# A third bank for the latent products, residual rows loaded at once, an output stage in halves, and earlier branch weights

### What does this kernel compute?

```python
u = rmsnorm(h, pre_norm_g[l])
proj = u @ w_in[l]
(cq, ckv, k_pe_raw, z_mla, fq, fk, fv, f_logit, z_fox, gate_a, gate_b) = jnp.split(proj, split_idx, axis=-1)
...
y_mla = (o_mla * jax.nn.silu(z_mla)) @ w_br_mla[l]
...
y_fox = (o_fox * jax.nn.silu(z_fox)) @ w_br_fox[l]
mixed = (jax.nn.sigmoid(gate_a) * y_mla + jax.nn.sigmoid(gate_b) * y_fox) @ w_out[l]
h = h + rmsnorm(mixed, post_norm_g[l])
```

### What was edited?

- Latent products go round three banks, the third in `ST[0]`; the rotary rows (`kpe`) move to the bank in `ST[1]` that the rotary tables (`cs`) use, and the tables are turned four at a time, in four turns of the loop.
- The 16 residual row blocks have a buffer each: three as before, 13 in `uT`, loaded when the last branch product is done; all loads stand ahead of the first store in SyncE's program.
- In the output stage VectorE scales in two halves and adds the residual to the second one, GpSimd adds it to the first. The sum of squares of the last tile is taken in two halves.
- The first two groups of branch weights are requested when the last pair's projections have ended.

```diff
+CS_TURNS = (5, 7, 12, 16)
...
-    XR = [view(OGAf, 20480 + i * 4096, [128, D], F32) for i in range(3)]
+    uT_flat = uT[:, :, :].rearrange("p c t -> p (c t)")
+    XR = [view(OGAf, 20480 + i * 4096, [128, D], F32) for i in range(3)] + [view(uT_flat, i * 4096, [128, D], F32) for i in range(13)]
...
+    LB = [PJP[:, 0, :], PJP[:, 1, :], ST[0][:, 1, :]]
...
-            if 4 <= i < 20:
-                k = i - 4
+            if i in CS_TURNS:
+                k = CS_TURNS.index(i)
...
-                te.transpose(out=ST[1][:, 1, 0:128], in_=CSO[:, k, :], identity=ident_f[:, :]).then_inc(*pe_done.up(("cs", k)))
+                for j in range(4):
+                    t = te.transpose(out=ST[1][:, 1, j * 128:(j + 1) * 128], in_=CSO[:, 4 * k + j, :], identity=ident_f[:, :])
+                t.then_inc(*pe_done.up(("cs", k)))
     def tensor_latent(blk):
...
-        if blk >= 2:
-            qt.wait_ge(dve_done, ("lat", blk - 2))
-            qt.wait_ge(act_done, ("ks", blk - 2))
+        if blk >= 3:
+            qt.wait_ge(dve_done, ("lat", blk - 3))
+            qt.wait_ge(act_done, ("ks", blk - 3))
...
     def scalar_output():
...
+            if m == 15:
+                for hh, event in enumerate(("half mix", ("mix", 15))):
+                    qa.wait_ge(pe_done, event)
+                    ae.activation(out=sqj2[:, hh * 512:(hh + 1) * 512], in_=YO[3][:, hh, :], func=AF.Square,
+                                  accum_out=stat[:, 15 * 8 + 4 * hh:15 * 8 + 4 * hh + 1]).then_inc(*act_done.up(("osq", 15) if hh else "half osq"))
+                continue
...
     def vector_output():
...
-                ve.scalar_tensor_tensor(out=RES[g].rearrange("p (a b) -> p a b", a=2), in0=YO[m % 4][:, :, :], scalar=stat[:, m * 8 + 2:m * 8 + 3],
-                                        in1=gpost_b.rearrange("p (a b) -> p a b", a=2), op0=ALU.mult, op1=ALU.mult).then_inc(*dve_done.up(("res", m)))
+                for hh in range(2):
+                    half = slice(hh * 512, (hh + 1) * 512)
+                    ve.scalar_tensor_tensor(out=RES[g][:, half], in0=YO[m % 4][:, hh, :], scalar=stat[:, m * 8 + 2:m * 8 + 3], in1=gpost_b[:, half],
+                                            op0=ALU.mult, op1=ALU.mult).then_inc(*dve_done.up(("res", m) if hh else ("half res", m)))
+                qv.wait_ge(dve_done, ("res", m))
+                qv.wait_ge(xr_in[m], m)
+                ve.tensor_tensor(out=RES[g][:, 512:1024], in0=RES[g][:, 512:1024], in1=XR[m][:, 512:1024], op=ALU.add).then_inc(*dve_done.up(("out", m)))
...
     def pool_next_weights(p, turn):
...
+        elif not p.mla and used == max(proj_end[x, False, 7] for x in "kvqz"):
+            pool_branch_weights(0, 0)
+            pool_branch_weights(0, 1)
...
     def pool_branches():
-        pool_branch_weights(0, 0)
-        pool_branch_weights(0, 1)
...
     def pool_output():
...
-                ge.tensor_tensor(out=RES[g][:, :], in0=RES[g][:, :], in1=XR[g][:, :], op=ALU.add).then_inc(*pool_done.up(("out", m)))
+                ge.tensor_tensor(out=RES[g][:, 0:512], in0=RES[g][:, 0:512], in1=XR[m][:, 0:512], op=ALU.add).then_inc(*pool_done.up(("out", m)))
...
     def sync_program():
...
+        for m in range(3):
+            load_residual(m)
+        qs.wait_ge(pe_done, ("branch", 63))
+        for m in range(3, 16):
+            load_residual(m)
+        for m in range(16):
+            qs.wait_ge(dve_done, ("out", m))
+            qs.wait_ge(pool_done, ("out", m))
+            se.dma_start(out=outd_b[m, :, :], in_=RES[m % 3][:, :]).then_inc(*out_done[m % 3].up(m, 16))
```

More of the change, by code:

```diff
@@ L397, in build_program @@
     gpost_in = signal("gpost_in")
-    xr_in = [signal("xr_in%d" % i) for i in range(3)]
+    xr_in = [signal("xr_in%d" % i) for i in range(16)]
     out_done = [signal("out_done%d" % i) for i in range(3)]
@@ L458, in tensor_preamble @@
         qt.wait_ge(consts_made, "all")
-        freed.update({0: (dve_done, ("lat", NB - 1)), 1: (dve_done, ("lat", NB - 2)), 2: (dve_done, ("ut", NB - 1)), 3: (dve_done, ("ut", NB - 2))})
+        freed.update({0: (dve_done, ("lat", NB - 3)), 1: (dve_done, ("lat", NB - 2)), 2: (dve_done, ("ut", NB - 1)), 3: (dve_done, ("ut", NB - 2))})
         for i in range(NB + 10):
@@ L490, in tensor_preamble @@
                         qt.wait_ge(dve_done, ("kpe", k - 1))
+                    qt.wait_ge(dve_done, ("cs", sum(turn < i for turn in CS_TURNS) - 1))
                     for j in range(nb):
-                        t = te.transpose(out=ST[0][0:32, 1, :].bitcast(BF16)[:, j * 128:(j + 1) * 128], in_=KPR[k % 2][:, j, :], identity=ident_bf[:, :])
+                        t = te.transpose(out=ST[1][0:32, 1, :].bitcast(BF16)[:, j * 128:(j + 1) * 128], in_=KPR[k % 2][:, j, :], identity=ident_bf[:, :])
                     t.then_inc(*pe_done.up(("kpe", k)))
-            if 4 <= i < 20:
-                k = i - 4
+            if i in CS_TURNS:
+                k = CS_TURNS.index(i)
                 qt.wait_ge(act_done, ("table", 1))
@@ L498, in tensor_preamble @@
                     qt.wait_ge(dve_done, ("cs", k - 1))
-                te.transpose(out=ST[1][:, 1, 0:128], in_=CSO[:, k, :], identity=ident_f[:, :]).then_inc(*pe_done.up(("cs", k)))
+                runs = [n for n, (b0, nb) in enumerate(KPE_RUNS) if b0 + nb + 5 < i]
+                if runs:
+                    qt.wait_ge(dve_done, ("kpe", runs[-1]))
+                for j in range(4):
+                    t = te.transpose(out=ST[1][:, 1, j * 128:(j + 1) * 128], in_=CSO[:, 4 * k + j, :], identity=ident_f[:, :])
+                t.then_inc(*pe_done.up(("cs", k)))
     def tensor_latent(blk):
-        pj = blk % 2
         qt.wait_ge(wl_in, "all")
         qt.wait_ge(dve_done, ("ut", blk))
-        if blk >= 2:
-            qt.wait_ge(dve_done, ("lat", blk - 2))
-            qt.wait_ge(act_done, ("ks", blk - 2))
+        if blk >= 3:
+            qt.wait_ge(dve_done, ("lat", blk - 3))
+            qt.wait_ge(act_done, ("ks", blk - 3))
         first = 0 if own(blk) else 256
         for c in range(8):
-            t = te.matmul(PJX[pj][:, first:432], lhsT=uT[:, c, blk * 128:(blk + 1) * 128], rhs=WL[:, c, first:432], start=(c == 0), stop=(c == 7))
+            t = te.matmul(LB[blk % 3][:, first:432], lhsT=uT[:, c, blk * 128:(blk + 1) * 128], rhs=WL[:, c, first:432], start=(c == 0), stop=(c == 7))
         t.then_inc(*pe_done.up(("lat", blk)))
@@ L657, in tensor_output @@
                     t = te.matmul(YO[g][:, hh, :], lhsT=MT[:, c, m * 128:(m + 1) * 128], rhs=WO[:, c, hh * 512:(hh + 1) * 512], start=(c == 0), stop=(c == 7))
+                if m == 15 and hh == 0:
+                    t.then_inc(*pe_done.up("half mix"))
             t.then_inc(*pe_done.up(("mix", m)))
@@ L698, in scalar_preamble @@
                 s0 = blk * 8 + 3
-                L = PJX[blk % 2]
+                L = LB[blk % 3]
                 qa.wait_ge(pe_done, ("lat", blk))
@@ L749, in scalar_output @@
         for m in range(16):
-            qa.wait_ge(pe_done, ("mix", m))
             if m:
                 qa.wait_ge(act_done, ("osq", m - 1))
+            if m == 15:
[4 more added lines that the diff above has]
+                continue
+            qa.wait_ge(pe_done, ("mix", m))
             ae.activation(out=sqj2.rearrange("p (a b) -> p a b", a=2), in_=YO[m % 4][:, :, :], func=AF.Square,
@@ L824, in vector_preamble @@
                     rows = K0E[0][64:96, b0 * 128:(b0 + nb) * 128] if b0 < NB0 else K1[0][64:96, (b0 - NB0) * 128:(b0 - NB0 + nb) * 128]
-                    vector_copy(rows, ST[0][0:32, 1, :].bitcast(BF16)[:, 0:nb * 128], ("kpe", k))
-            if 5 <= i < 21:
-                k = i - 5
+                    vector_copy(rows, ST[1][0:32, 1, :].bitcast(BF16)[:, 0:nb * 128], ("kpe", k))
+            if i - 1 in CS_TURNS:
+                k = CS_TURNS.index(i - 1)
                 qv.wait_ge(pe_done, ("cs", k))
-                vector_copy(CSN[:, k * 128:(k + 1) * 128], ST[1][:, 1, 0:128], ("cs", k))
+                vector_copy(CSN[:, k * 512:(k + 1) * 512], ST[1][:, 1, :], ("cs", k))
             if i == 4:
@@ L994, in vector_output @@
                 qv.wait_ge(act_done, ("osq", i))
+                if i == 15:
+                    ve.tensor_tensor(out=stat[:, 120:121], in0=stat[:, 120:121], in1=stat[:, 124:125], op=ALU.add).then_inc(*dve_done.up("sums"))
+                    qv.wait_ge(dve_done, "sums")
                 ve.tensor_scalar(out=stat[:, i * 8 + 1:i * 8 + 2], in0=stat[:, i * 8:i * 8 + 1], scalar1=1.0 / D, scalar2=0.25 * RMS_EPS, op0=ALU.mult, op1=ALU.add).then_inc(*dve_done.up(("ms", i)))
@@ L1165, in pool_output @@
                 g = m % 3
-                qg.wait_ge(dve_done, ("res", m))
-                qg.wait_ge(xr_in[g], m)
-                ge.tensor_tensor(out=RES[g][:, :], in0=RES[g][:, :], in1=XR[g][:, :], op=ALU.add).then_inc(*pool_done.up(("out", m)))
+                qg.wait_ge(dve_done, ("half res", m))
+                qg.wait_ge(xr_in[m], m)
```

(3 more changed lines are left out.)

### What does the profiler show before the change?

How to read it: one execution, slowest core, us unless ns; L and a number is a source line. 1 busy time by engine, 2 the same in 40 slices (tenths; PEclk the granted TensorE clock), 3 DMA queues, 4 the chain that set the end, 5 groups by cost and what they waited for, 6 DMA issues and landing times.

```text
span 2046.5 us, 35124 instructions; the slowest of 8 cores (2037.5 to 2046.5 us)
## 1 busy us (share of the span) xinstructions
PE 1888.2 (92%) x11585; PEld 972.5 (48%) x11787; DVE 943.1 (46%) x1645; ACT 1344.1 (66%) x1825; POOL 368.5 (18%) x441
## 2 busy tenths in 40 slices
PE   4669899999999999999999999999999999799997
PEld 2434444444444444555555555555655554344443
DVE  7866556555646556343434433443434342122223
ACT  4647688888888888767676767677676768211122
POOL 5741010111101111001110101010101000102447
PEclk9979999999999999999999999999999999899999
DMA  6610010000000000001010101010000100325218
GB/s 190 178 46 10 4 23 1 10 1 10 4 8 10 1 11 1 12 3 22 3 22 3 22 3 22 3 17 8 7 16 9 16 3 1 58 35 98 40 28 288
DMA packets 26735, 63.79 MB, mean 31 GB/s; under 512 B 3584, under 2 KB 8000, under 8 KB 26496
## 3 DMA queue, kind: packets, MB, share of 16 engines
q0 software_dynamic: 14896, 23.43, 7.5%
q1 hardware_dynamic: 11664, 38.09, 5.9%
HBM read 74.65 MB, written 9.19 MB: 41 GB/s over the span
## 4 chain that ended last, share of the span: by engine, by line
PE 80%; ACT 7%; issue 5%; DVE 4%; DMA 2%; POOL 1%; ACTq 0%; DVEq 0%; SPq 0%; POOLq 0%
PE ST L577 23%; PE OP L594 20%; PE PJ L549 6%; PE PJ L544 6%; PE PJ L528 5%; ACT ARENA L735 4%; PE ST L640 3%; PE ST L642 3%; PE PJ L553 3%; ACT FLr L735 2%; DVE ARENA L765 1%; PE PJ L642 1%; PE OP L642 1%; PE OP L640 1%; PE PJ L510 1%
## 5 line engine op out<-in xcount | busy, mean ns | idle before, releaser
L735 ACT ACTIVATE ARENA<-ST 128x1024 bf16<-128x1024 f32 (+3 forms) x1056 | 897.7, 869 | 291.8 <-PE ST L577 186.4
L577 PE MATMUL ST<-ARENA 128*128 128x512 bf16 (+6 forms) x2098 | 568.0, 345 | 25.6 <-ACT ARENA L735 9.7
L765 DVE CAST ARENA<-PJ 64x512 bf16<-64x512 f32 (+3 forms) x594 | 326.1, 567 | 440.1 <-PE PJ L544 137.0
L594 PE MATMUL OP<-ARENA 128*128 128x512 bf16 (+3 forms) x1500 | 407.2, 343 | 3.8 <-DVE ARENA L765 0.2
L735 ACT ACTIVATE FLr<-ST 128x1024 bf16<-128x1024 f32 (+3 forms) x352 | 305.5, 868 | 95.9 <-PE ST L577 53.3
L577 PEld LDWEIGHTS ST<-ARENA 128*128 128x128 bf16 (+1 forms) x2112 | 181.0, 98 | 251.4 <-issue 129.2
L594 PEld LDWEIGHTS OP<-ARENA 128*128 128x128 bf16 x1584 | 144.8, 97 | 140.8 <-issue 0.7
L1122 POOL TENSOR_TENSOR OGBf<-TMP,ARENA 64x512 bf16<-64x512 f32 x64 | 73.7, 1151 | 679.3 <-DVE TMP L923 679.3
L1122 POOL TENSOR_TENSOR OGAf<-TMP,ARENA 64x512 bf16<-64x512 f32 x64 | 73.7, 1152 | 572.3 <-DVE TMP L923 571.0
L549 PE MATMUL PJ<-WBIG,uT 128*128 128x128 bf16 x2112 | 150.3, 219 | 0.5
L549 PEld LDWEIGHTS PJ<-WBIG,uT 128*128 128x128 bf16 x2112 | 133.3, 97 | 33.8 <-issue 1.8
(11 more groups left out here) (190 smaller groups left out, 1981.2 us busy)
## 6 DMA issues: line engine op xcount, KB each, us to landing
OGAf<-xl SPq DMA_DIRECT2D x37, 512.0 KB, 6.4
WBIG<-w_grp POOLq DMA_DIRECT2D x48, 256.0 KB, 3.7
out<-ARENA SPq DMA_DIRECT2D x16, 512.0 KB, 4.5
ARENA<-xl SPq DMA_DIRECT2D x12, 512.0 KB, 4.6
WBIG<-w_bra POOLq DMA_DIRECT2D x8, 256.0 KB, 4.1
TKreg<-w_brf POOLq DMA_DIRECT2D x8, 256.0 KB, 3.9
TKreg<-w_grp POOLq DMA_DIRECT2D x8, 256.0 KB, 4.7
OGAf<-w_out POOLq DMA_DIRECT2D x2, 1024.0 KB, 19.3
```

What stands on the lines that cost most here:

```text
L577: t = te.matmul(ST[s][:, j, 0:n], lhsT=key_block(G, blk)[0:rows, :], rhs=QX[G.head][0:rows, G.M * 512 + off:(G.M + 1) * 512], start=True, ...
L594: t = te.matmul(OP[G.slot_o][:, off:512], lhsT=value_block(G, blk), rhs=PT[G.n % 4][:, j, 0:n], start=(G.first and j == 0), stop=(G.last a ...
L735: ae.activation(out=PT[it.n % 4][:, 0:ng, 0:it.width], in_=ST[it.n % 2][:, 0:ng, 0:it.width], func=AF.Exp, scale=float(MLA_SCALE if it.mla ...
L765: ve.tensor_copy(out=out, in_=in_).then_inc(*dve_done.up(*event))
```

### How fast was the old version?

| what | value |
|---|---|
| time, median of 3 | 2048.54 us |
| profiled execution: time, span of its slowest core | 2047.5 us, 2046.5 us |
| TensorE, ScalarE, VectorE, GpSimd busy | 92%, 66%, 46%, 18% |
| TensorE's granted clock, mean | 0.986 |
| TensorE busy in 20:120 us | 12.4 to 14.7 of each 20 us |
| TensorE busy in 1740:1760 us | 8.2 of 20 us |
| TensorE busy in 1760:2020 us | 19.9 of each 20 us |

### What was predicted before the run?

The prediction took TensorE (92% busy) to bound the kernel, so only its waits could pay: 2048.5 - 13 (turn) - 4 (first stage) - 1 (output, net) = 2030 us, range 2020 to 2041.

### Faster or slower?

New time over old: 0.9921, so faster.

| | before | after |
|---|---|---|
| executions | 2047.99 and 2048.54 us | 2031.27 to 2032.94 us, median 2032.15 us |
| ratio | | 0.9921, 95% interval 0.9897 to 0.9945 |
| profiled execution: time, span of its slowest core | 2047.5, 2046.5 us | 2032.94, 2031.9 us |
| TensorE busy | 92% | 94% |

What follows compares the result with a forecast made beforehand.

Steps and rivals of the forecast that it cites:

- largest term: Turn from attention to branch products: 11.4 us off for TensorE's wait for weights, 1.6 us for the half-clock start, 13 us.
- the output stage: End of the kernel: about 3 us saved by halved additions, 2 us charged for loads before stores, net 1 us gained.
- the stall of the eighth tile: Output stage: with three result buffers, TensorE's eighth tile stalls soon after 24 us behind the residual loads; 2 us charged.
- The time given to the loads: Output stage: 13 residual loads of 0.524 MB before every store need 22.6 us at 301 GB/s.
- the halved additions: After the last product: GpSimd's two whole-row additions of 4.74 us, halved between two engines, should save about 3 us.
- The first stage: Third bank loosens the latent products' loop, at most 10 to 15% of about 95 us; with merged rotary copies, 4 us counted.
- the pace of the loop: First stage: every second latent product starts 5.73 us after the one that had its bank, which must be emptied first.
- merging 16 rotary copies into 4: First stage: the merged rotary copies take about 2 us from VectorE, within the 4 us counted there.

### Why was the prediction nearly right in sum and wrong in its parts?

The forecast was 2030 us, 18.5 less than before (its terms, 13, 4 and 1, add up to 18), with a range of 2020 to 2041; the kernel takes 2032.15. **The main cause of the gain is the one forecast as its largest term: branch weights that no longer wait for the last gated product.** With that part alone in the kernel before, TensorE's wait of 10.6 us ahead of the branch products fell to 0.1, the products lost their half-clock start (223.2 to 221.2 us), and the kernel took 2034.02 and 2035.71 us. Forecast 13 us, measured 12.5 by these two stages. What the rest of the change brings and costs nearly cancels, and there the forecast failed:

- **The step that failed: the output stage.** I counted 3 us gained at the end less 2 us for stores behind loads, net 1 us gained. Measured: 0.9 gained, 4.0 lost, net 3.1 us lost. The mechanism of the loss was foreseen, the stall of the eighth tile included: 13 residual loads of 0.524 MB are issued ahead of the first store, which landed after 13.8 us, the median one after 2.7. The time given to the loads was near as well: forecast 22.6 us, and the first store landed 25 us after the first of them was issued. The size of the loss was not: I charged 2 us for the wait (2.57 us on the slowest core, 2.6 in the mean) and nothing for the half clock behind it (1.7 us on six of the eight cores). With ten of the loads issued between the stores the stage went back from 59.4 to 55.4 us. The Trainium skill ("DMA: Bandwidth & Descriptors", section "Queues, rings and completion order") says that each DMA engine takes the descriptors of an issuer's row in ring order; the 13.8 us agree. That the store was held by its place in the queue, and not by 13 loads moving at once, is not shown apart.
- At the end, where I counted 3 us, I saw the halved additions but not VectorE's order: its work for the last tile stands behind that for the tile before. On the slowest core after the change the sum of the last tile's squares is formed at 2023.23 us, and GpSimd has the last tile's scale by 2024.34, but VectorE scales and adds the tile before until 2026.44:

```profile
2023.23 0.16 DVE L1016 TENSOR_TENSOR stat<-stat 128x1 f32<-128x1 f32 x1
...
2023.67 1.41 DVE L1028 SCALAR_TENSOR_TENSOR ARENA<-OP,stat,OGAf 128x512 f32<-128x512 f32 x2
2023.79 0.55 POOL L1191 TENSOR_TENSOR stat<-stat,mhalf 128x1 f32<-128x1 f32 x1 [1.19 <-DVE stat L1018]
...
2025.25 1.19 DVE L1032 TENSOR_TENSOR ARENA<-ARENA,uT 128x512 f32<-128x512 f32 x1 [0.17 <-DVE ARENA L1028]
...
2026.36 1.40 DVE L1028 SCALAR_TENSOR_TENSOR ARENA<-PJ,stat,OGAf 128x512 f32<-128x512 f32 x2
...
2027.93 1.18 DVE L1032 TENSOR_TENSOR ARENA<-ARENA,uT 128x512 f32<-128x512 f32 x1 [0.17 <-DVE ARENA L1028]
```

  So the last tile's scaling starts 2.0 us after it could have; that is the most the order can have cost. I also took the 11.1 us of one core for the end before; the mean of the cores was 10.5, and 9.6 after. No run changed that order, so this part is read, not tested.
- **The first stage** gained 6.8 us where I forecast 4, and mostly elsewhere. I read the 5.73 us between two products into one bank as the pace of the loop. The loop gained 2.6 us in 99; VectorE, busy 17.6 of 20 us after the change, seems to hold its pace, which no run tested. The other 4.3 us came behind the last block, where nothing else is left to do and each product had still to wait for its bank: from the last block norm to the last transposed latent 14.2 us before, 9.9 after, and 14.4 with the third bank alone undone. The 2 us that I gave to merging 16 rotary copies into 4 are there in VectorE's work (16 copies of 0.28 us before, 4 of 0.68 after), but did not show in the stage: with the third bank alone undone and the merged copies kept it took 112.3 us, against 111.5 in the kernel before.
- **Not foreseen: attention takes 2.0 us more.** Nothing in it was changed. Pair by pair the two traces agree within 0.3 us but for the first pair (114.6 and 116.4 us in the mean). There TensorE waits some 70 us after the first score in both kernels, and in the changed one the half clock lasts longer on most cores; windows of the kernel after:

```profile
205.00:212.00 7.00, 4.89 (x18) 2.08 (x19) 6.07 (x13) 2.05 (x2) 1.15 (x1) 0.50 0.00 1
212.00:216.00 4.00, 4.00 (x13) 1.57 (x12) 1.05 (x4) 2.05 (x2) 0.00 (x0) 0.60 0.00 0
```

  In the kernel before, the two stretches behind the same wait show 0.51 and 1.00:

```profile
211.00:218.00 7.00, 4.35 (x17) 2.00 (x19) 6.30 (x13) 2.05 (x2) 1.05 (x1) 0.51 0.00 0
218.00:222.00 4.00, 4.00 (x22) 1.88 (x20) 2.01 (x6) 3.17 (x4) 0.09 (x1) 1.00 0.01 4
```

  By the granted clock of each core the half clock behind that wait lasts some 7 us on all eight cores before and some 10 us on seven of them after, about 3.4 us more, which cost 1.7 of the 2.0 us. With the early weights alone and the old first stage attention took 1604.6 us; with the new first stage and the loads between the stores 1606.7. With the third bank alone undone it still took 1605.8, though the first stage was as long as before. So it seems to come with something in the new first stage other than its third bank or its length; which part, and why the clock stays low longer behind the same wait, is open.

In sum: -12.5 (turn), -6.8 and +0.5 (first stage and start), +2.0 (attention), +3.1 (output), -13.7 us in the mean of the cores, where the forecast's terms make -18. The output stage is 4.1 us short of its term, attention 2.0, turn and start 0.5 each, and the first stage 2.8 over. That these errors cancel in part, and that the measured time fell by 16.4 us where the mean of the cores in the two profiled executions fell by 13.8, is luck: the sum came nearer than its terms deserve.

### What carries over to other kernels?

A weight load that waited for a late, unrelated step of its issuer's program gave the largest gain here, 12.5 us: ask when its buffer is really free and issue it there. Thirteen loads issued at once held the first store of the same queue for 13.8 us, and TensorE in the end with it; with only three issued ahead and the rest between the stores no tile waited. A third bank gave a loop that kept VectorE busy 17.6 of 20 us only 2.6 us in 99, but 4.3 us at the loop's end, where the remaining steps are a bare chain. And a wait of the engine that sets the pace can cost more than its length: price the clock behind it too.

### What did the runs show of the hardware that was not expected?

- A wait of 2.57 us of TensorE in the output stage cost 1.7 us more by the clock: the sixteen products behind it took 5.30 us instead of 3.62, at a granted clock of 0.53, and those of the next tile full clock again. The length of the wait alone does not tell whether this comes: on core 2 a wait of 2.21 us had the half clock behind it, and on core 7 one of 3.01 us had not:

```profile
1989.27 3.61 PE L668 MATMUL PJ<-OGAf,ARENA 128*128 128x512 bf16 x16 [3.01 <-DVE ARENA L1028]
```

- While the 13 loads were under way the core's DMA engines moved 349 GB/s over 20 us (1966 to 1986 us), where no 20 us of the kernel before show more than 311 (from 2017 us). In windows of 3 us the two differ little: at most 418 after, 410 before (26 to 29 us).
